# Decay rows by DMA and a split sum of squares at the join of two heads

**Profile.** How to read it: one execution, slowest core, us unless ns; L and a number is a source line. 1 busy time by engine, 2 the same in 40 slices (tenths; PEclk the granted TensorE clock), 3 DMA queues, 4 the chain that set the end, 5 groups by cost and what they waited for, 6 DMA issues and landing times.

```text
span 1886.7 us, 24395 instructions
## 1 busy us (share of the span) xinstructions
PE 1801.9 (96%) x10038; PEld 1088.6 (58%) x10038; DVE 1011.6 (54%) x1654; ACT 634.5 (34%) x1052; POOL 383.7 (20%) x302
## 2 busy tenths in 40 slices
PE   6999999999999999999899999899999999999997
PEld 4778888888888888888533333333333333333332
DVE  7456655665553555434645545454454545454457
ACT  6323332333243655112232332323233232323234
POOL 0335333433333334543100000000000000000001
PEclk9999999999999999999899999999999999999998
DMA  8222222322232214627799999999999999999998
GB/s 280 77 68 68 68 68 68 84 53 67 68 98 68 67 52 164 200 97 268 280 393 428 426 426 427 426 427 427 426 427 426 427 426 426 427 426 426 426 426 336
DMA packets 147792, 503.30 MB, mean 267 GB/s; under 512 B 16696, under 2 KB 107064, under 8 KB 118880
## 3 DMA queue, kind: packets, MB, share of 16 engines
q1 hardware_dynamic: 142736, 492.67, 66.3%
q0 software_dynamic: 4944, 9.05, 1.3%
HBM read 496.84 MB, written 13.76 MB: 271 GB/s over the span
## 4 chain that ended last, share of the span: by engine, by line
PE 72%; DMA 22%; DVE 4%; ACT 1%; issue 1%; SPq 0%; POOLq 0%; POOL 0%; DVEq 0%; ACTq 0%
DMA ring<-in_w_up 21%; PE bank L2427 17%; PE bank L1993 12%; PE bank L1994 11%; PE bank L1995 11%; PE bank L2436 4%; PE bank L2400 4%; PE bank L2130 2%; PE bank L2135 1%; PE bank L2209 1%; PE bank L2456 1%; PE bank L2220 1%; PE bank L2230 1%; DVE bns L1288 1%; DVE half L1383 1%
## 5 line engine op out<-in xcount | busy, mean ns | idle before, releaser
L2427 PE MATMUL bank<-ring,xbT 128*64 128x512 f32 x2048 | 469.4, 601 | 34.7 <-DMA ring<-in_w_up 29.7
L772 POOL TENSOR_TENSOR wlo<-raw,whi 128x512 fp32r<-128x512 f32 x232 | 321.9, 1419 | 461.4 <-ACT whi L904 328.3
L1827 DVE TENSOR_TENSOR r<-r,bank 128x512 f32<-128x512 f32 x464 | 287.3, 680 | 178.4 <-PE bank L2400 178.4
L2427 PEld LDWEIGHTS bank<-ring,xbT 128*64 128x64 f32 x2048 | 145.6, 137 | 310.8 <-issue 308.9
L1993 PE MATMUL bank<-hTh,wlo 128*128 128x512 f32 x704 | 295.1, 419 | 0.5 <-DVE hTl L1313 0.4
L1994 PE MATMUL bank<-hTl,whi 128*128 128x512 f32 x704 | 276.3, 392 | 0.0
L1995 PE MATMUL bank<-hTh,whi 128*128 128x512 f32 x704 | 276.2, 392 | 0.0
L2436 PE MATMUL bank<-ring,hidT 128*64 128x512 f32 x976 | 216.3, 595 | 0.5 <-ACT hidT L1184 0.5
L820 POOL DMA_INDIRECT xb<-h_scr,idx_tok x32 | 33.8, 1056 | 837.2 <-PE bank L2412 827.6
L1832 DVE TENSOR_TENSOR yhl<-yw,yhl 64x512 fp32r<-64x512 f32 x120 | 82.7, 689 | 207.8 <-ACT yhl L1206 205.0
L1204 ACT ACTIVATE yw<-bank,wts_all 64x512 f32<-64x512 f32 x120 | 81.8, 681 | 233.4 <-PE bank L2436 231.1
(11 more groups left out here) (357 smaller groups left out, 1993.4 us busy)
## 6 DMA issues: line engine op xcount, KB each, us to landing
ring<-in_w_down SPq DMA_DIRECT2D x61, 2048.0 KB, 24.5
ring<-in_w_gate SPq DMA_DIRECT2D x59, 2048.0 KB, 25.8
ring<-in_w_up SPq DMA_DIRECT2D x59, 2048.0 KB, 21.4
raw<-in_w_in SPq DMA_DIRECT2D x44, 1024.0 KB, 5.6
raw<-in_w_o SPq DMA_DIRECT2D x16, 1024.0 KB, 5.1
ring<-in_w_gate SPq DMA_DIRECT2D x10, 1024.0 KB, 11.6
ring<-in_w_up SPq DMA_DIRECT2D x10, 1024.0 KB, 9.8
xt<-in_x SPq DMA_DIRECT2D x4, 1024.0 KB, 8.9
```

Of the source, the lines that this page charges most:

```text
L772: i = pool.tensor_tensor(wlo[sl][:, part, :], raw[sl][:, :].rearrange("p (k n) -> p k n", k=KD)[:, part, :], whi[sl][:, part, :].bitcast(F ...
L1827: dve.tensor_tensor(v, v, comb_bank(q, tt)[:, :], ALU.add).then_inc(comb_done, 1)
L2427: i = mm(GU[SLOTS * h:SLOTS * (h + 1), :], xT_[:, k, :], w[:, at_ * F:(at_ + 1) * F], start=k == 0, stop=k == KD - 1)
```

**Timings so far.**

| what | value |
|---|---|
| median of three, us | 1887.29 |
| profiled execution: its time / its span, us | 1888.29 / 1886.7 |
| PE busy (share of the span) | 1801.9 us (96%) |
| DVE busy | 1011.6 us (54%) |
| ACT busy | 634.5 us (34%) |
| chain that ended last | PE 72%, DMA 22%, DVE 4% |
| heads of the delta rule | about 75 to 590 us |
| first expert weights asked for | 861.02 us |

**Reference program.**

```python
gc = jnp.cumsum(to_chunks_s(g.astype(f32)), -1)
decay = jnp.exp(jnp.where(tril, gc[..., :, None] - gc[..., None, :], -jnp.inf))
L = jnp.where(strict, jnp.einsum('nbhik,nbhjk->nbhij', kb, kc) * decay, 0.0)
attn = jnp.einsum('nbhik,nbhjk->nbhij', qc, kc) * decay
q_dec = qc * jnp.exp(gc)[..., None]
...
o_a = o_a * lax.rsqrt(jnp.mean(o_a * o_a, -1, keepdims=True) + RMS_EPS) * gdn_norm_w.astype(jnp.float32) * jax.nn.silu(z)
```

**Modification.** The cumulated decays of all heads are made once more in transposed form by one product (32 rows of 128), copied to SBUF and stored in DRAM; for each head a DMA reads its four rows back, broadcast over the partitions, into `gb`. The broadcast copy and the four transposes go, and the readers of the transposed bank read `gb`. The sum of squares T["A"] is split in a rounded part (ScalarE) and the rest (VectorE), and two rounded products with ones, accumulated in one bank, take the place of one float32 product. They come behind the next head's queries and two strip steps, not ahead of the queries.

```diff
@@ -145,6 +145,7 @@
             return nc.dram_tensor(name, shape, dt).ap()
 
         h_scr = dram("h_scr", (S, D), F32)
+        g_scr = dram("g_scr", (TT, HEADS, P), F32)
         h1_scr = dram("h1_scr", (S, D), F32)
         slot_rows = dram("slot_rows", (E * CAP, 2), I32)
         h_scr_v = h_scr.rearrange("(t p) d -> p t d", p=P)
@@ -199,8 +200,12 @@
         x64 = at("x64", ATT + 2 * KB * names.index("X"), [P, TT, H])
         zt64 = at("zt64", ATT + 2 * KB * names.index("X") + KB, [P, TT, H])
         a64 = [at(f"a64_{i}", ATT + 2 * KB * names.index("A") + KB * i, [P, TT, H]) for i in range(2)]
+        sqh = at("sqh", MX + 20 * KB, [P, S], F32R)
+        sql = at("sql", MX + 22 * KB, [P, S], F32R)
+        ones_r = at("ones_r", MX + 24 * KB, [P, P], F32R)
         vn = at("vn", o, [P, P]); o += 512
-        rr = at("rr", o, [P, P]); o += 512
+        rr = at("rr", o, [P, P])
+        g_rows = at("g_rows", o, [TT * HEADS, P]); o += 512
         st = at("st", o, [P, P]); o += 512
         assert o <= CN, o
 
@@ -374,12 +379,12 @@
         taps = sem("taps")
         tanh_done = sem("tanh_done")
         silu = [sem(f"silu{j}") for j in range(4)]
-        gb_ready = sem("gb_ready")
+        g_copied = sem("g_copied"); g_stored = sem("g_stored"); g_loaded = sem("g_loaded")
         kss_done = sem("kss_done")
         kn_step = sem("kn_step")
         kn_root = sem("kn_root")
         q_sq = sem("q_sq"); o_sum = sem("o_sum")
-        gc_row = sem("gc_row"); exp_row = sem("exp_row"); diff = sem("diff"); dec_exp = sem("dec_exp"); dec = sem("dec")
+        exp_row = sem("exp_row"); diff = sem("diff"); dec_exp = sem("dec_exp"); dec = sem("dec")
         qd_done = sem("qd_done")
         gram_qk = sem("gram_qk"); LA_done = sem("LA_done")
         tr_ps = sem("tr_ps")
@@ -391,7 +396,7 @@
         vn_ps = sem("vn_ps"); vn_done = sem("vn_done")
 
         ks = sem("ks"); rr_done = sem("rr_done"); s_ps = sem("s_ps"); s_done = sem("s_done")
-        o_ps = sem("o_ps"); o_sq = sem("o_sq"); o_ss = sem("o_ss"); o_root = sem("o_root"); o_inv = sem("o_inv")
+        o_ps = sem("o_ps"); o_sq = sem("o_sq"); o_ss = sem("o_ss"); osq_hi = sem("osq_hi"); osq_lo = sem("osq_lo"); o_root = sem("o_root"); o_inv = sem("o_inv")
         o_nrm = sem("o_nrm"); o_done = sem("o_done")
 
 
@@ -603,15 +608,32 @@
             def head_cols(it):
                 return lambda j: w_in_v[:, :, bass.ds(it * P + j * HEADS * DK, P)]
 
+            def decay_rows(n):
+                W(sp, zt_done, (LEVELS + 1) * (n - 1))
+                sp.dma_start(gb[:, :, :], g_scr[:, n - 1, :].partition_broadcast(P)).then_inc(g_loaded, 16)
+
             for t in range(TT):
                 sp.wait_ge(ln_norm, t + 1)
                 sp.dma_start(h_scr_v[:, t, :], xt[t][:, :]).then_inc(h_stored, 16)
             sp.wait_ge(strip_lo, 1)
             sp.dma_start(raw[slot(2)][:, :].rearrange("p (k n) -> p k n", k=KD), head_cols(0)(2)).then_inc(raw_loaded[slot(2)], 16)
             strip_loads(0, head_cols(0), js=[3])
-            for it in range(1, HEADS):
-                strip_loads(it, head_cols(it))
-            strip_loads(HEADS, lambda j: w_in_v[:, :, C_BK + P * j:C_BK + P * (j + 1)])
+            strip_loads(1, head_cols(1), js=[0])
+            sp.wait_ge(g_copied, 1)
+            sp.dma_start(g_scr.rearrange("c h p -> (c h) p"), g_rows[:, :]).then_inc(g_stored, 16)
+            sp.wait_ge(g_stored, 16)
+            decay_rows(1)
+            strip_loads(1, head_cols(1), js=[1, 2, 3])
+            for it in range(2, HEADS):
+                strip_loads(it, head_cols(it), js=[0, 1])
+                decay_rows(it)
+                strip_loads(it, head_cols(it), js=[2, 3])
+            def kv_cols(j):
+                return w_in_v[:, :, C_BK + P * j:C_BK + P * (j + 1)]
+
+            strip_loads(HEADS, kv_cols, js=[0, 1])
+            decay_rows(HEADS)
+            strip_loads(HEADS, kv_cols, js=[2, 3])
 
             sp.wait_ge(silu[2], HEADS)
             sp.wait_ge(silu[3], HEADS)
@@ -950,11 +972,15 @@
                 i.then_inc(kss_done, 1)
                 act.wait_ge(diff, 4 * n)
                 act.activation(T["Ed"][:, :], T["dm"][:, :], ACT.Exp, scale=-1.0).then_inc(dec_exp, 1)
-                act.activation(T["qd"][:, :], B2[:, :], ACT.Exp).then_inc(exp_row, 1)
+                act.activation(T["qd"][:, :], gb[:, :, :].rearrange("p c i -> p (c i)"), ACT.Exp).then_inc(exp_row, 1)
 
             def key_root(n):
                 act.wait_ge(kss_done, n)
                 act.activation(kn[:, K_V, :], kn[:, K_SS, :], ACT.Sqrt, bias=eps[:, 1:2]).then_inc(kn_root, 1)
+
+            def squares_hi(n):
+                act.wait_ge(o_sum, n)
+                act.activation(sqh[:, :], T["A"][:, :], ACT.Copy).then_inc(osq_hi, 1)
 
             def out_root(n):
                 act.wait_ge(o_ss, n)
@@ -1001,6 +1027,7 @@
                         out_v(0)
 
                 gdn3(it, between)
+                squares_hi(it)
                 if not last:
                     ahead(it + 1)
                     tanh(it, 2)
@@ -1358,6 +1385,7 @@
             dve.wait_ge(small_T, 4)
             gcv = B0[:, 128:128 + TT * HEADS].rearrange("p (c n) -> p c n", c=TT)
             glv = B0[:, 256:256 + TT * HEADS].rearrange("p (c n) -> p c n", c=TT)
+            dve.tensor_copy(g_rows[:, :], B0[0:TT * HEADS, 384:384 + P]).then_inc(g_copied, 1)
             link(dve.tensor_copy(w_(2), gcv))
             link(dve.tensor_copy(w_(5), glv))
             link(dve.tensor_tensor(w_(4), w_(5), w_(2), ALU.subtract))
@@ -1410,13 +1438,10 @@
             def mask(l, rows=slice(0, P)):
                 return wide(K_MASK + l * H, rows)
 
-            def decay_columns(n):
-                dve.tensor_copy(gb[:, :, :], over(par(n, 2))).then_inc(gb_ready, 1)
-
             def decay_steps(n):
-                dve.wait_ge(gc_row, n)
+                dve.wait_ge(g_loaded, 16 * n)
                 for c in range(TT):
-                    dve.tensor_scalar(tiles("dm")[:, c, :], B2[:, c * P:(c + 1) * P], par(n, 2)[:, c:c + 1], 0.0,
+                    dve.tensor_scalar(tiles("dm")[:, c, :], gb[:, c, :], par(n, 2)[:, c:c + 1], 0.0,
                                       ALU.subtract, ALU.max).then_inc(diff, 1)
 
             def norms(n):
@@ -1507,6 +1531,10 @@
                 dve.wait_ge(o_sq, n)
                 dve.wait_ge(q_sq, n)
                 dve.tensor_tensor(T["A"][:, :], T["A"][:, :], T["q"][:, :], ALU.add).then_inc(o_sum, 1)
+
+            def squares_lo(n):
+                dve.wait_ge(osq_hi, n)
+                dve.tensor_tensor(sql[:, :], T["A"][:, :], sqh[:, :].bitcast(F32), ALU.subtract).then_inc(osq_lo, 1)
 
             def finish(n):
                 dve.wait_ge(o_root, n)
@@ -1541,8 +1569,6 @@
                     conv(it, 1, [3])
                 if gdn:
                     inverse_corner(it)
-                if not last:
-                    decay_columns(it + 1)
 
                 def between(c):
                     if c < TT - 1 and not last:
@@ -1557,18 +1583,22 @@
                 if not last:
                     W(dve, o_sum, it)
                     act_silu(0, it + 1)
+                    if gdn:
+                        squares_lo(it)
                     decay_steps(it + 1)
                     conv(it, 2, range(2 if gdn else 0, CONV))
                     norms(it + 1)
                     gdn1(it + 1)
 
             dve.wait_ge(par_done, 1)
+            dve.tensor_copy(ones_r[:, :], ones)
             dve.wait_ge(zero_pad, 5)
             dve.wait_ge(table_zero, 16)
             iteration(0, gdn=False)
             for it in range(1, HEADS):
                 iteration(it)
             iteration(HEADS, last=True)
+            squares_lo(HEADS)
             finish(HEADS)
 
             def biased(u, r):
@@ -2054,7 +2084,8 @@
             pe.wait_ge(bd_done, BD_G)
             g_all = wk[:, 1, :, :].rearrange("p c h -> p (c h)")
             mm(B0[:, 128:128 + TT * HEADS], tri, g_all, start=True, stop=True)
-            mm(B0[:, 256:256 + TT * HEADS], ones, g_all, start=True, stop=True).then_inc(small_T, 1)
+            mm(B0[:, 256:256 + TT * HEADS], ones, g_all, start=True, stop=True)
+            mm(B0[0:TT * HEADS, 384:384 + P], g_all, tri, start=True, stop=True).then_inc(small_T, 1)
 
             def ch(name, c):
                 return T[name][:, c * P:(c + 1) * P]
@@ -2077,10 +2108,6 @@
                 for c in range(TT):
                     i = pe.transpose(BS[:, c * P:(c + 1) * P], ch("k", c), ident)
                 i.then_inc(tr_ps, 1)
-                pe.wait_ge(gb_ready, n)
-                for c in range(TT):
-                    i = pe.transpose(B2[:, c * P:(c + 1) * P], gb[:, c, :], ident)
-                i.then_inc(gc_row, 1)
                 for c in range(TT):
                     i = mm(B0[:, c * P:(c + 1) * P], ch("k", c), ch("k", c), start=True, stop=True)
                 i.then_inc(gram_qk, 1)
@@ -2093,15 +2120,14 @@
```

(12 more changed lines are left out.)

**Effect.** Change in run time: -0.64%.

The kernel after takes 1875.56 us (median of four, 1873.94 to 1877.08) against 1887.24 us: ratio 0.9936, 95% interval 0.9924 to 0.9948. That is 11.7 us less, where 6.1 us and a floor of 1879.5 us were forecast. The profiled execution took 1873.94 us, the fastest of the four; its span is 1872.3 us, 14.4 us under the span of before.

The account below looks back on a forecast made before the run. TensorE was taken to bound the heads, with everything after following it; 3.0 us from the product and 3.1 us from the transposes sum to 6.1 us saved, giving 1881.2 us, range 1879.5 to 1884.5.

Parts of the forecast that it names:

- What bounds the heads: In the heads TensorE sets the pace, waiting only twice between 80 and 600 us, 2.1 and 2.6 us.
- Four transposes a head, 0.44 us, seven times: Transposes of the broadcast decay columns leave TensorE: 0.44 us a head, for seven heads whose keys follow a scan, 3.1 us.
- One float32 product against two rounded ones, 0.38 us: Sum of squares on TensorE: 0.85 us becomes 0.47 us, saving 0.38 us for each of eight heads, 3.0 us.
- The eighth saving: The product's 0.38 us was counted for eight heads, the transposes' saving for only seven.
- The added copies, subtractions and decay loads are hidden: ScalarE copies (about 0.6 us), VectorE subtractions (about 0.7 us) and decay loads finish before TensorE needs them, costing nothing.
- The danger named ahead of the result: Decay load late or delaying strip loads: TensorE waits 1 to 1.5 us at eight joins, about 1891 us; slower given 0.06.
- The start, taken as nothing: At the start, a small product and two VectorE copies added, VectorE's wait for the transposes removed: no net effect.
- Everything behind the heads just moves with them: Out projection and expert weights, first loads issued at 861.02 us, follow TensorE, so time removed in the heads moves them.

**Why the prediction was too small, and what was right.**

The time came out as 1875.6 us, where 1881.2 us was forecast with 1879.5 to 1884.5 us as range (before: 1887.24 us): the direction was right, the size half of what was measured. The main part of the gain is the one forecast, 6.0 us in seven head periods; the part that was missed is mainly a branch of TensorE ahead of the experts, which no longer stalled, and to a lesser part a better start.

**What bounds the heads: right.** The forecast took TensorE to be the pace of the heads and everything behind to follow it. Seven head periods shrank by 6.0 us in all, and the first expert weights were asked for at 852.96 instead of 861.02 us.

**Four transposes a head, 0.44 us, seven times: right.** With the decay rows by DMA alone, and the sum of squares as before, the period of a head fell from 61.92 to 61.49 us, 0.43 us.

**One float32 product against two rounded ones, 0.38 us: right.** The pair takes 0.46 us where the one took 0.85; with the split sum of squares alone the period fell by 0.41 us to 61.51, and the kernel took 1885.57 us against 1888.37. The eighth saving, behind the last head, hardly shows: from the last head's output to the branch all causes together gave 0.3 us.

**The added copies, subtractions and decay loads are hidden: right.** The rest of the squares was ready at 515.63 us for a product at 517.72. The decay loads took 4.7 us to land and no join waited for one. The danger named ahead of the result, a decay load that comes late or holds up the strip loads at each join (1891 us), did not happen.

**The start, taken as nothing: too small by 2 us, and a second step that failed.** VectorE's shorter chain brought 0.4 us. About 1.6 us more came from a short stretch at half clock: before, it lies between 98 and 108 us (granted clock 0.83), where TensorE sets the pace; after, between 84 and 94 us, ahead of a wait for VectorE, which shrank from 2.6 to 0.5 us and took it in. The stretch came early in the three kernels with decay rows by DMA and late in the kernel before and the one with the split squares alone. It came early too in the kernel before with 190 waiting instructions at its start (0.83 in 90 to 100 us, and the wait 1.4 us), so moving it does not need the change; what places it stays open. The 2 us are not firm either: in the two other kernels with decay rows the gain up to the first head's output was 1.3 and 1.4 us.

**Everything behind the heads just moves with them: this step failed, and it is the main cause of the miss.** Ahead of the experts TensorE branches around a block for leftover tokens. That branch took 6.24 us before and 0.38 us after. The change takes some 64 instructions out of TensorE's code ahead of the branch (the transposes, above all), which puts it at another place in the pieces of 16,384 bytes in which the code is fetched, and TensorE then goes on at once. With 66 waiting instructions put in at the very start of the changed kernel, and nothing else, the branch took 6.26 us again and the kernel 1880.75 us, 5.2 us more than the 1875.56 us without them. The kernel before with 190 such instructions had a branch of 0.36 us. So the place of the code switches the stall off and on, with the change and without it. What it is worth here: TensorE's idle time ahead of the first expert product was 4.89 us before and is gone; the padded kernel took 5.2 us more than the kernel after, or 4.1 us with each measured against its own runs of before. So 4 to 5 us of the 11.7 are code layout, beside 6.0 us in the joins and up to 2 us at the start. The Trainium skill, "Runtime: NRT & Kernel Launch", section "Instruction fetch mechanics", says that code is fetched in sequence in 16 KiB blocks and that a taken branch to a block outside the window waits for a DMA; the traces agree as far as they show it: fetches of 16,384 bytes, and a branch that took 5.88 to 6.26 us in the long case, ending 2.4 us behind the start of a fetch each time, and 0.36 to 0.38 us in the short. That the target was outside the window in the one case and inside in the other is inferred.

The trace of before held the sign: the chain that ended last has 4.14 us of "issue" at 926.47 us, a wait for nothing that the profile shows, in front of the first expert product. I had read it and taken it as fixed.

**The sum, corrected.** With the branch as slow as before, the change gave 7.6 us (1888.37 to 1880.75). The two profiles differ by 7.7 us: 1.4 us at the start, 5.9 us in the joins, 0.7 us in the experts, less 0.2 us between the heads and the branch. That is near the forecast's 6.1 us. With the fast branch the measured gain is 11.7 us. The marks of the two profiles sum to 14.4 us; the 2.7 us between the two come from which executions were profiled, 1.1 us above the median before (1888.29 against 1887.24) and 1.6 us below it after (1873.94 against 1875.56).

**What to carry to other kernels.**

Where an engine has no gaps, work taken off it is worth its steps in the timeline, start to next start, times how often it lies on the chain. An "issue" wait in the chain right behind a branch is a cost that a change of the instruction count anywhere ahead of it can switch on or off: compare the branch's own duration, and shift the code by a few dozen waiting instructions to see what the change is worth without it, here 7.6 us of 11.7. Put them where the engine idles and keep them few: 66 fitted into the idle time at the start (first product at 15.84 against 15.75 us), 190 did not (26.70 us).

**What the runs showed of the hardware that was not expected.**

- One and the same compare-and-branch of TensorE took 0.36, 0.38, 0.38, 5.88, 6.24 and 6.26 us in six kernels, and its place in the code (104 to 108 or 170 to 174, counted in trace entries modulo 256) tells the two groups apart.
- 190 instructions that wait for a semaphore that had its value held TensorE until 26.70 us. They could start when the first tile of x landed, at about 6.0 us, so that is 0.11 us each, an estimate from the two times; 0.05 us was what I had reckoned with.
- A stretch of 3.4 us at half clock cost 1.6 us where TensorE was the pace; where it lay ahead of a wait for VectorE, that wait shrank from 2.6 to 0.5 us instead.
- A decay load of 256 KB, read from 2 KB of DRAM, took 4.4 to 5.6 us to land, about as long as a strip of 1,024 KB (5.6 us).
